# Delta rule: inverses built from 32 by 32 tiles, eight matrices at a time, and another pace of the fill

**Trace summary.** One profiled execution on the slowest core, in us unless ns is written; L12 is line 12 of the kernel. 1 busy time (PEld: TensorE's weight loads), 2 busy tenths in 40 slices (PEclk: granted clock), 3 DMA queues, 4 the chain that ended last, 5 costly groups with the idle time before them and its releaser, 6 DMA issues.

```text
span 486.5 us, 6292 instructions; the slowest of 8 cores (482.3 to 486.5 us)
## 1 busy us (share of the span) xinstructions
PE 442.1 (91%) x2131; PEld 305.3 (63%) x2131; DVE 264.7 (54%) x577; ACT 242.8 (50%) x431; POOL 247.6 (51%) x227
## 2 busy tenths in 40 slices
PE   3999999999998799798988999999999999998983
PEld 3687867868755578587867888344545555544542
DVE  0676898572458135575588321311243654756884
ACT  4636788953742743643343526042256445344752
POOL 1365877733524245375666814100158777837632
PEclk9999999999999999799998999999999999998998
DMA  7977241210234223312134212699999989898900
GB/s 216 325 227 270 77 129 44 89 41 2 88 121 139 86 88 116 143 45 88 49 94 162 88 43 71 214 299 330 343 323 297 318 257 287 286 287 280 318 0 25
DMA packets 23767, 81.54 MB, mean 168 GB/s; under 512 B 3118, under 2 KB 4006, under 8 KB 23608
## 3 DMA queue, kind: packets, MB, share of 16 engines
q1 hardware_dynamic: 22722, 78.38, 49.4%
q0 software_dynamic: 800, 2.74, 1.5%
q10 hardware_dynamic: 214, 0.03, 0.0%
HBM read 78.34 MB, written 2.80 MB: 167 GB/s over the span
## 4 chain that ended last, share of the span: by engine, by line
PE 67%; DVE 17%; ACT 8%; issue 6%; DMA 2%; ACTq 0%; DVEq 0%
PE pg L769 49%; PE pm L769 14%; ACT t_tmp L1651 2%; DVE t_uv L1262 2%; DVE t_WL L1171 2%; DVE t_more_WL L1171 2%; ACT L1651 2%; ACT t_WH L1651 1%; PE pm L992 1%; DVE t_uv L1255 1%; DVE t_ug L1255 1%; DMA t_kvT<-in_x_dram 1%; ACT t_more_WH L1651 1%; DVE t_tmp L1502 1%; DMA t_raw<-in_weights_dram 1%
## 5 line engine op out<-in xcount | busy, mean ns | idle before, releaser
L2041 POOL TENSOR_TENSOR t_WL<-t_raw,t_WH 128x512 fp32r<-128x512 f32 (+1 forms) x56 | 98.9, 1777 | 111.3 <-ACT t_WH L1651 111.0
L769 PEld LDWEIGHTS pm<-t_tmp 128*128 128x128 f32 x344 | 48.8, 194 | 16.7 <-issue 7.3
L769 PE MATMUL pm<-t_tmp 128*128 128x128 f32 x344 | 53.4, 281 | 4.6 <-ACT t_tmp L1651 4.6
L1651 ACT ACTIVATE t_tmp<-pm 128x512 f32<-128x512 f32 (+1 forms) x52 | 27.5, 530 | 49.3 <-PE pm L992 29.3
L1651 ACT ACTIVATE t_WH<-t_raw 128x512 fp32r<-128x512 f32 (+2 forms) x59 | 46.3, 806 | 11.2 <-PE pg L769 7.9
L769 PE MATMUL pg<-t_XH,t_WH 128*128 128x512 f32 (+1 forms) x120 | 50.4, 420 | 0.9 <-DVE t_XL L1164 0.8
L769 PE MATMUL pg<-t_XL,t_WH 128*128 128x512 f32 (+1 forms) x120 | 46.9, 390 | 0.0
L2147 POOL TENSOR_TENSOR t_tmp<-t_tmp,t_lev 128x256 f32<-128x256 f32 x40 | 30.3, 766 | 27.4 <-PE pm L992 12.7
L769 PE MATMUL pg<-t_XH,t_WL 128*128 128x512 f32 x112 | 43.8, 391 | 0.0
L1651 ACT ACT_TABLE_LOAD x27 | 34.6, 1283 | 1.7 <-PEq L2299 1.3
L1512 DVE SCALAR_TENSOR_TENSOR t_tmp<-pm,t_tmp 128x256 f32<-128x256 f32 x32 | 13.6, 424 | 39.8 <-PE pm L769 38.9
(11 more groups left out here) (355 smaller groups left out, 1016.7 us busy)
## 6 DMA issues: line engine op xcount, KB each, us to landing
t_raw<-in_weights_dram SPq DMA_DIRECT2D x76, 512.0 KB, 5.1
t_more_raw<-in_weights_dram SPq DMA_DIRECT2D x30, 512.0 KB, 6.7
t_last_raw<-in_weights_dram SPq DMA_DIRECT2D x28, 512.0 KB, 6.7
t_kvT<-in_x_dram SPq DMA_DIRECT2D x4, 512.0 KB, 7.4
t_tmp<-in_mem_prompt_dram SPq DMA_DIRECT2D x1, 1024.0 KB, 12.2
t_memT<-in_mem_cols_dram SPq DMA_DIRECT2D x1, 1024.0 KB, 15.0
t_Kn<-in_cache_mem_k_dram SPq DMA_DIRECT2D x1, 1024.0 KB, 7.4
t_Vn<-in_cache_mem_v_dram SPq DMA_DIRECT2D x1, 1024.0 KB, 8.1
```

What stands on the lines that cost most here:

```text
L769: return pe.matmul(out, lhsT, rhs, start=start, stop=stop)
L1651: return act.activation(out, in_, fn, **kw)
L2041: q = pool.tensor_tensor(low_of(n)[:, m], buffer(n)[:, m], high_of(n)[:, m].bitcast(F32), ALU.subtract)
```

**Timings so far.**

| | before |
|---|---|
| median of 3 runs | 490.72 us (490.61 to 491.65) |
| the profiled execution, its time | 488.55 us |
| its span, slowest core (core 6) | 486.5 us |
| PE busy | 442.1 us (91%), 2131 instructions |
| weight loads (PEld) | 305.3 us (63%) |
| DVE busy | 264.7 us (54%) |
| ACT busy | 242.8 us (50%) |
| POOL busy | 247.6 us (51%) |
| share of the chain that ended last | PE 67%, DVE 17%, ACT 8%, issue 6%, DMA 2% |

**Reference program.**

```python
def gated_delta_rule(q, k, v, g, beta, s0):
    ...
    gcum = jnp.cumsum(g, axis=-1)
    gamma = jnp.exp(jnp.where(incl, gcum[..., :, None] - gcum[..., None, :], -jnp.inf))
    kk = jnp.einsum('nbhid,nbhjd->nbhij', k, k)
    m = jnp.eye(c) + jnp.where(strict, beta[..., :, None] * kk * gamma, 0.0)
    rhs = jnp.concatenate([v * beta[..., None], k * (beta * jnp.exp(gcum))[..., None]], axis=-1)
    sol = lax.linalg.triangular_solve(m, rhs, left_side=True, lower=True, unit_diagonal=True)
    ...
    def step(s, inp):
        v_new = u_c - w_c @ s
        o = qd_c @ s + qk_c @ v_new
        s = gl_c * s + kd_c.T @ v_new
        return s, o
```

**Modification.** The delta rule is cut in three parts. Part A (`gda`) forms the 16 strictly lower matrices, transposed and with a minus sign, and keeps all of them in one tensor `LT`. Part `inv` inverts them in two halves of eight matrices (tiles 0 and 1, then 2 and 3): four levels within 32 by 32 diagonal blocks, all eight matrices and four blocks in each step, as 32 by 32 products that use the four quadrants of TensorE on the diagonal; then one level of 32 by 32 blocks across, and one of 64 by 64. The transposes within 32 by 32 blocks are made by VectorE. Part C (`gdn`) is the recurrence over the tiles, three phases a tile. The whole takes 30 steps of the schedule. Over them 65 per cent of the fill is given (PACE), and the rest comes behind them, one phase of the other mixer for each part of it. The product of a matrix of ones with two diagonal rows' tiles becomes four transposes of a broadcast column.

```diff
-def gdn_phases(c):
-    out = ["rows", "decay", "mask", "L", "turn"]
-    for l in range(1, LEVELS):
+HALF = TILES // 2
+ALL = HEADS * HALF
+B32 = P // 32
+SMALL = 5
+def inverse_phases():
+    out = ["c"]
+    for l in range(1, SMALL):
         out += [f"T{l}", f"X{l}"]
-    return out + ["vnew", "o"]
+    return out + ["T5", "Y5", "T6", "Y6"]
+def gdn_steps():
+    at = {}
+    def put(k, *items):
+        at.setdefault(k, []).extend(items)
+    def both(what, c, *phs):
+        return [(what, c, p, ph) for ph in phs for p in range(2)]
+    for half, first in enumerate(INV_FROM):
+        for k, ph in enumerate(inverse_phases()):
+            put(first + k, ("inv", half, ph))
+    for c in range(TILES):
+        for k, ph in enumerate(("gb", "decay", "kk")):
+            put(A_FROM[c] + k, *both("gda", c, ph))
+        put(C_FROM + 3 * c, *(both("gdn", c, "rows") if c == 0 else []), *both("gdn", c, "ks"))
+        put(C_FROM + 3 * c + 1, *both("gdn", c, "vnew"))
+        put(C_FROM + 3 * c + 2, *(both("gdn", c + 1, "rows") if c < OWN else []), *both("gdn", c, "o"))
+    return [at[k] for k in sorted(at)]
+PACE = 0.65
+A_FROM, INV_FROM, C_FROM = (0, 2, 4, 6), (5, 9), 18
...
+    for i, items in enumerate(seq):
+        for k, item in enumerate(items):
+            out.append(item)
+            while f < len(fill) and given * total * len(items) < PACE * (i * len(items) + k + 1) * whole:
                 out += [fill[f]] if fill[f] else []
                 given += cost(fill[f])
                 f += 1
+        if f >= hg_from and hg_begin is None:
+            hg_begin = i
+        while hg_begin is not None and hn < len(hg) and hn * (total - 3 - hg_begin) < (i + 1 - hg_begin) * len(hg):
+            if hg[hn][0] == OWN and ("l2", 4) not in out:
+                break
+            out.append(("hg", *hg[hn]))
+            hn += 1
+    for x in fill[f:]:
+        out += [x] if x else []
+        if x and x[0] == "part" and hn < len(hg):
+            out.append(("hg", *hg[hn]))
+            hn += 1
+    f = len(fill)
+    out += [("hg", *x) for x in hg[hn:]]
+    hn = len(hg)
...
+        INV_BANK = (pm[:, 2, :], pg[1][:, 1, :])
+        INV_TMP = ((3, 4, 7, 9), (0, 10, 5, 8))
...
+        lev32 = sb("lev32", [P, SMALL, 32])
+        ident32 = sb("ident32", [P, 32])
...
+            def gda(c, p, ph):
+                tile = slice(c * P, (c + 1) * P)
+                did, bank_ = gdn_pe[p].did, GB_BANK[c][p]
+                if ph == "gb":
+                    if c == 0:
+                        pe.wait_ge(*l2_act.at(3, "cp"))
+                        pe.wait_ge(*rg_act.at(2, "i"))
+                        pe.wait_ge(*gate_dve.at(0, "gl"))
+                    elif c == 1:
+                        pe.wait_ge(*post_dve.at(G_OF[("v", 3)], "tap3"))
+                    else:
+                        pe.wait_ge(*gdn_dve[p].at("A0" if c == 2 else "A2", "LT"))
+                    for x, r in enumerate((2, 0)):
+                        for h in range(2):
+                            i = 4 * c + 2 * p + h
+                            q = pe.transpose(half_of(bank_, x)[:, h, :], gv[:, r, i:i + 1].to_broadcast([P, P]), ident[:])
+                    q.then_inc(*did(f"A{c}", "gb"))
+                elif ph == "kk":
+                    if c == 0:
+                        pe.wait_ge(*l2_dve.at(0, "k1"))
+                    pe.wait_ge(*gdn_act[p].at(f"A{c}", "gbe"))
+                    k = kvT[:, 2 * p:2 * p + 2, tile]
+                    each(half_of(bank_, 0), lambda h: k[:, h, :], lambda h: k[:, h, :]).then_inc(*did(f"A{c}", "kk"))
...
+            def inv(half, ph):
+                did, dve, act_, pool_ = inv_pe[half].did, inv_dve[half], inv_act[half], inv_pool[half]
+                t, (It, Ix, I64) = inv_tmp(half), inv_bank(half)
+                mats = range(ALL)
+                l = int(ph[1:]) if ph != "c" else 0
+                def blocks(out, lhs, rhs):
+                    for m in mats:
+                        for b in range(B32):
+                            q = mm(out[q32(b), m, :], lhs[q32(b), m, :], rhs[q32(b), m, :])
+                    return q
+                if ph[0] == "T" and l < SMALL:
+                    pe.wait_ge(*pool_.at(0, f"B{l}"))
+                    pe.wait_ge(*dve.at(0, f"x{l - 1}"))
+                    blocks(It, t["B"][l % 2], t["X"]).then_inc(*did(0, ph))
+                elif ph[0] == "X":
+                    pe.wait_ge(*act_.at(0, f"t{l}"))
+                    pe.wait_ge(*dve.at(0, f"y{l - 1}"))
+                    blocks(Ix, t["Y"], t["T"]).then_inc(*did(0, ph))
+                elif ph == "T5":
+                    pe.wait_ge(*dve.at(0, f"x{SMALL - 1}"))
+                    for m in mats:
+                        for b in (0, 2):
+                            q = mm(It[q32(b + 1), m, :], LT[q32(b), ALL * half + m, q32(b + 1)], t["X"][q32(b), m, :])
+                    q.then_inc(*did(0, ph))
+                elif ph == "Y5":
+                    pe.wait_ge(*act_.at(0, "t5"))
+                    pe.wait_ge(*dve.at(0, f"y{SMALL - 1}"))
+                    for m in mats:
+                        mm(Ix[q32(1), m, :], t["Y"][q32(1), m, :], t["T"][q32(1), m, :])
+                        for b in (0, 2):
+                            q = mm(Ix[q32(b), m, :], t["T"][q32(b + 1), m, :], t["Y"][q32(b + 1), m, :])
+                    q.then_inc(*did(0, ph))
+                elif ph == "T6":
+                    pe.wait_ge(*act_.at(0, "y12"))
+                    pe.wait_ge(*dve.at(0, "x21"))
+                    for m in mats:
+                        q = mm(I64[64:P, m, :], LT[0:64, ALL * half + m, 64:P], t["XT"][0:64, m, :])
+                    q.then_inc(*did(0, ph))
+                elif ph == "Y6":
+                    pe.wait_ge(*act_.at(0, "t6"))
+                    for m in mats:
+                        q = mm(I64[0:64, m, :], t["XT"][64:P, m, :], LT[64:P, ALL * half + m, 64:P])
+                    q.then_inc(*did(0, ph))
...
-                elif ph[0] in "TX":
-                    l = int(ph[1:])
-                    Rt, Rx = (half_of(b, 0) for b in level_banks(p, l))
-                    if ph[0] == "T":
-                        pe.wait_ge(*(pool_.at(c, f"B{l}") if l > 1 else dve.at(c, "B1")))
-                        pe.wait_ge(*(dve.at(c, f"X{l - 1}") if l > 1 else act_.at(c, "X0")))
-                        q = each(lambda h: Rt[:, h, :], lambda h: level_block(p, l)[:, h, :], lambda h: T(2)[:, h, :])
-                        if l > 1:
-                            for h in range(2):
-                                q = pe.transpose(half_of(level_banks(p, l)[0], 1)[:, h, :], T(2)[:, h, :], ident[:])
-                        q.then_inc(*did(c, f"T{l}"))
-                        return
-                    if l < last:
-                        pe.wait_ge(*act_.at(c, f"T{l}"))
-                        each(lambda h: Rx[:, h, :], lambda h: T(5)[:, h, :], lambda h: T(0)[:, h, :]).then_inc(*did(c, f"X{l}"))
-                        return
-                    if c == OWN:
-                        pe.wait_ge(*dve.at(c - 1, "in"))
-                    each(lambda h: Rx[:, h, :], lambda h: kT_[:, h, :], lambda h: S[:, h, :]).then_inc(*did(c, "ks"))
-                    pe.wait_ge(*act_.at(c, f"T{l}"))
-                    each(lambda h: Rt[:, h, :], lambda h: T(0)[:, h, :], lambda h: T(5)[:, h, :]).then_inc(*did(c, f"U{l}"))
...
+                    each(lo, lambda h: kT_[:, h, :], lambda h: S[:, h, :]).then_inc(*did(f"V{c}", "ks"))
+                elif ph == "vnew":
+                    if c % HALF == 0:
+                        pe.wait_ge(*inv_dve[c // HALF].at(0, "y6"))
+                    pe.wait_ge(*dve.at(f"V{c}", "QKT" if c == OWN else "r"))
...
+            def inv(half, ph):
+                dve, pe_ = inv_dve[half], inv_pe[half]
+                t, (It, Ix, I64) = inv_tmp(half), inv_bank(half)
+                mats = slice(ALL * half, ALL * half + ALL)
+                def turn(to, name):
+                    flat = [x.rearrange("p m j -> p (m j)") for x in (t[to], t["XY".replace(to, "")])]
+                    settle(dve)
+                    v.transpose(flat[0], flat[1]).then_inc(*dve.did(0, name))
+                if ph == "c":
+                    for p in range(2):
+                        v.wait_ge(*gdn_dve[p].at(f"A{HALF * half + HALF - 1}", "LT"))
+                    for b in (2, 3):
+                        q = v.tensor_copy(t["LT"][q32(b)], LT[q32(b), mats, q32(b)])
+                    q.then_inc(*dve.did(0, "lt"))
+                    v.wait_ge(*inv_act[half].at(0, "lt"))
+                    v.wait_ge(const_ready, CONSTS)
+                    settle(dve)
+                    v.memset(t["XT"][q32(0), :, q32(1)], 0.0)
+                    v.tensor_tensor(t["Y"], t["LT"], over(lev32[:, 0, :], ALL), ALU.mult).then_inc(*dve.did(0, "l0"))
+                    settle(dve)
```

(184 more changed lines are left out.)

213 lines of the change are left out of this document (69 added, 144 removed).

**Outcome.** The kernel now needs 2.8% less time.

| | before | after |
|---|---|---|
| median | 490.67 us (4 runs) | 477.3 us (474.33 to 478.57, 4 runs) |
| ratio, 95% interval | | 0.9718 [0.967, 0.9767] |
| the profiled execution's span, slowest core | 486.5 us | 475.3 us |
| span of core 6 | 486.5 us | 470.4 us |
| PE busy, instructions | 442.1 us, 2131 | 419.4 us, 2915 |

The kernel is 13.4 us faster. Every measured time here is the median of a kernel's fast runs; a few runs in a slower state, in which the cores of one die show a lower clock, are left out.

A forecast was written before the change was run, and what follows sets the result against it. TensorE was taken to set the time, with waits second: 54 and 3 us removed, 43 and 3 us added, net 11 us less; 490.7 - 11 + 4 = 484 us, 8 times in 10 between 465 and 506 us.

The forecast's parts named there:

- Removed, 54 us and perhaps 3 more: Inverses' levels: 480 large TensorE records go at 0.11 us each, 54 us; transposes for the product with ones may give 3 us.
- The 3 us for the product with ones: Exchanging the product with ones for transposes may save some 3 us of TensorE, an estimate.
- Added, 43 us: New inverses: 1,248 records of mostly 32 by 32 products on TensorE, taken at 0.034 us each, 43 us.
- The strongest way to the other side: Small products bound by issue, load and product in turn, 0.055 us a record, 69 us: 510 us; slower had 0.37.
- The allowance of 3 us for changes between small and large products: On TensorE, changing between small and large products was taken to add 3 us.
- Given back, 4 us, as the last 35 per cent of the fill meets the other mixer's levels and GpSimd's splitting: Last 35 per cent of the fill, projections of w_k and w_v: some of the other mixer's levels waited for, 4 us.

**Why the prediction named the right side and too small a gain.**

The forecast was 484 us, 6.7 us less than before. Measured were 13.4 us less. The time lies inside the range of 465 to 506 us, the side was right, and the size was half of the measured one: terms of the sum were mis-sized, in both directions. That the errors offset each other in part was luck.

**The main cause.** The kernel is faster because TensorE, which sets the end of that stretch, has far less to do for the inverses. 480 records of 128 by 128 gave way to 1,248 small ones. Issuing the 480 a second time in the kernel before made it 41 us slower; the 1,248 small ones take 20 us of TensorE's busy time in the trace. By these two prices that leaves about 21 us, of which about 10 us are lost again to a lump in the schedule (below). The product with ones, exchanged for transposes, adds some 3 us. 21 - 10 + 3 is 14 us, and 13.4 us were measured; with the lump taken apart the kernel was 24.2 us faster than before, for 21 + 3 us by the prices. This is a sum of prices from several kernels: no run kept the old inverses under the new order of work, so how the gain divides between the two is not measured. Giving the whole fill between the steps instead of 65 per cent kept the gain (472.1 us), so the pace is not its source.

**"Removed, 54 us and perhaps 3 more": too large.** The step took 480 records at 0.11 us, the spacing of six that follow each other. With the same records doubled they cost 0.10 us of busy time and 0.085 us of the kernel's, 41 us, since part of them stands where TensorE would wait for ScalarE's copies anyway. The 3 us for the product with ones were not tested by a run; the rows agree with them: over the whole kernel 16 records of 128 by 512, 0.43 us apart, gave way to 32 transposes 0.11 us apart, 3.4 us less (an estimate).

**"Added, 43 us": this is the step that failed most.** The step had no row for a 32 by 32 product, and took a quarter of a large one plus something for issue, 0.034 us a record. The trace of the changed kernel has 64 of them in 0.75 us with a tail of 0.20 us, 0.009 us each; when the four levels within the blocks were issued twice, 64 more records lengthened a run by 0.54 us, which is 0.0084 us each. That is 12 times less than a large record's 0.10 us, though the columns are four times fewer. What the step left out is the overlap of the four quadrants of the array: it said that neighbours may overlap, and took nothing for it. The trace shows the overlap. For eight matrices, four products each in four quadrants last 0.75 us, three each in three quadrants 0.70 us, and two each in two quadrants 0.69 us. So a record costs its own quadrant about 0.034 us, which is the step's price, and four quadrants work side by side. The Trainium skill, "TensorEngine Tiling (Array Packing)", section "Tiling Modes", says that different tiles of the array load weights and multiply in parallel; by that rule the trace agrees, as neither weight load nor product is paid in full for each. Its section "Instruction Overhead" gives about 60 cycles for each matmul; an estimate from it is 31 us for 1,248 records at 2.4 GHz. The measured 0.009 us a record is about a third of such a price, and the measurement decides. For the whole kernel the small products cost 20 us by their busy time, with the 64 by 64 ones and the tails. The strongest way to the other side, small products at 0.055 us, had the right question and the wrong end of it. The allowance of 3 us for changes between small and large products was not tested by itself.

**"Given back, 4 us, as the last 35 per cent of the fill meets the other mixer's levels and GpSimd's splitting": right in kind, wrong in place and size.** In the changed kernel the fill behind the steps is dense: from 250 to 270 us TensorE is busy for 18.95 of 20 us while GpSimd splits weights. The levels do not meet that fill at all. Eighteen phases stand together ahead of it, because the loop holds them until a condition is met and then catches up at once, and TensorE runs through them at 3.0 us a level, at half clock from 209 to 240 us. With these phases set one behind each part of the remaining fill, nothing else changed, the kernel took 466.5 us, 10.8 us less. The prediction read the diff's loop as a spreading of work and did not follow it to the order that it makes.

**The clock, which the prediction left out.** From about 190 us on TensorE idles between short runs of products (12.54 of 20 us busy). Ahead of the lump it stands still for 4.00 us, up to 210.16 us, and the clock falls in that wait, at 209 us. The rows of the lump show the four products of a level in 2.04 us; with other work between the levels they take 1.02 us. Over the stretch 44 us were granted half the clock after the change, 10 us before, and 24 us with the levels spread. As the busy time at half clock rose from 9.8 to 32.9 us, half of the difference, 12 us, is time that the same work would not need at full clock (an estimate from the 2.04 and 1.02 us). Here idle time is thus paid a second time in the work beside it. The clock's dips before 150 us remain in every variant with 65 per cent of the fill.

**What stays open.** About 8.5 us more of idling than before are left even with the levels spread (27.1 us against 18.6 us). With the whole fill between the steps the time was 472.1 us, so more fill early is no remedy by itself; 4.4 us of that kernel's idle time are waits for instructions among the small products. Which wait sets the end of each thin place was not isolated.

**What to carry to other kernels.**

Where an engine is full, count its work in spacings of records that follow each other, never in the durations of single ones; and for a form that no row has, double it once on the chip before a sum rests on it. For small products ask how many quadrants of the array neighbours use: here the quadrant's price was guessed right and the overlap was left out. A new order of work should be printed and read as a list: a loop with a quota and a condition can catch up all at once and leave a chain of small steps bare. When TensorE gets less to do, look at what kept it busy between serial steps, since here idle time also went with half the clock for the work that remained.

**What the runs showed of the hardware.**

- Products of 32 by 32 on four diagonal quadrants, float32 with two records each and one weight load for each record, are started every 0.0084 to 0.009 us; large ones of 128 by 128 every 0.10 to 0.11 us.
- The quadrants work side by side: eight matrices with four, three or two such products each, one for a quadrant, take 0.75, 0.70 and 0.69 us. Products of 64 by 64 that all use the same quarter of the array start every 0.06 us.
- Dense small products can outrun the fetching of instructions. With the products of the four levels within the 32 by 32 blocks issued twice, TensorE stopped eight times on one core in the midst of such runs, for 10.0 us in all and once for 2.73 us; with the whole fill between the steps and no product added, three times, for 4.4 us in all and once for 2.92 us. In the four kernels with small products 89 such stops on eight cores, between 108 and 215 us, all end 1.2 to 1.6 us after the last packet of the instruction queue has landed; no run changed the fetching by itself. The kernel with the doubled products has 2,048 more instructions on TensorE than the changed one, and its queue shows eight more packets (31 against 23, 0.51 against 0.38 MB). The Trainium skill, "Runtime: NRT & Kernel Launch", section "Instruction fetch mechanics", says that an engine fetches its instructions in blocks while it executes, and that the cost of a block's boundary is mostly hidden. By that sentence the stops should hardly show; with the products doubled they cost more (10.0 us) than the added products themselves (8.6 us).
- The same four products of 128 by 256 took 2.04 us in the bare chain of levels and 1.02 us where other products stood on both sides.
